# First attention: the turn of the last half row's probabilities moves ahead of the next half row's scores on TensorE

**Profiler page.** The page is one execution under the profiler, slowest core; times in us unless marked ns, Lnnn a source line. Parts: engine busy times, 40 slices in busy tenths (PEclk is TensorE's granted clock), DMA queues, the critical chain, the costliest instruction groups (busy, mean ns, idle before and its releaser), DMA issues.

```text
span 1775.3 us, 24278 instructions
## 1 busy us (share of the span) xinstructions
PE 1620.8 (91%) x8786; PEld 1332.8 (75%) x8786; DVE 1107.6 (62%) x1808; ACT 860.8 (48%) x1399; POOL 11.6 (1%) x36
## 2 busy tenths in 40 slices
PE   3999989899999999898679999798877799999998
PEld 1865548788888898777569999685665798979788
DVE  1436664754444456599945666686564578687795
ACT  3325545723232227687644444544332466556572
POOL 1000000000000000000000000000000000000000
PEclk9989999999999999999867999899897799999999
DMA  9268742423333322333323666443220289878792
GB/s 338 77 261 284 280 172 72 127 76 95 95 99 101 95 84 60 95 95 109 106 72 117 186 186 188 132 139 95 84 83 0 73 288 345 290 264 326 263 345 106
DMA packets 193627, 279.72 MB, mean 158 GB/s; under 512 B 12307, under 2 KB 111093, under 8 KB 187389
## 3 DMA queue, kind: packets, MB, share of 16 engines
q1 hardware_dynamic: 191888, 269.92, 45.7%
q0 software_dynamic: 1152, 8.39, 1.2%
q10 hardware_dynamic: 492, 0.18, 0.0%
HBM read 277.40 MB, written 1.05 MB: 157 GB/s over the span
## 4 chain that ended last, share of the span: by engine, by line
PE 72%; DVE 14%; ACT 8%; issue 3%; DMA 2%; ACTq 0%; SPq 0%; DVEq 0%; POOL 0%; POOLq 0%
PE bank L429 63%; DVE weights_lo L402 2%; PE bank L666 2%; ACT weights_hi L390 1%; PE bank L1240 1%; DVE work L2541 1%; PE bank L1224 1%; DMA work<-in_c_ctx_dram 1%; PE bank L1208 1%; DVE work L2578 1%; ACT act_hi L497 1%; DVE work L2588 1%; DVE x_and_ctx L2541 1%; DVE x_and_ctx L549 1%; ACT turn L501 1%
## 5 line engine op out<-in xcount | busy, mean ns | idle before, releaser
L402 DVE TENSOR_TENSOR weights_lo<-stage,weights_hi 128x1024 fp32r<-128x1024 f32 x332 | 394.3, 1220 | 82.5 <-ACT weights_hi L390 79.0
L390 ACT ACTIVATE weights_hi<-stage 128x1024 fp32r<-128x1024 f32 x332 | 337.3, 1055 | 157.4 <-PE bank L429 113.6
L429 PE MATMUL bank<-act_hi,weights_hi 128*128 128x256 f32 (+2 forms) x1072 | 345.5, 322 | 18.7 <-DVE weights_lo L402 9.6
L429 PE MATMUL bank<-act_lo,weights_hi 128*128 128x256 f32 (+2 forms) x1072 | 343.8, 321 | 0.0
L429 PE MATMUL bank<-act_hi,weights_lo 128*128 128x256 f32 (+2 forms) x1072 | 343.5, 320 | 0.0
L429 PEld LDWEIGHTS bank<-act_hi,weights_hi 128*128 128x128 f32 x1072 | 216.3, 202 | 33.8 <-DVE weights_lo L402 11.3
L429 PEld LDWEIGHTS bank<-act_lo,weights_hi 128*128 128x128 f32 x1072 | 216.2, 202 | 11.5
L429 PEld LDWEIGHTS bank<-act_hi,weights_lo 128*128 128x128 f32 x1072 | 216.1, 202 | 10.9
L429 PE MATMUL bank<-weights_hi,ff_hi 128*128 128x512 f32 x560 | 220.9, 395 | 1.9 <-DVE ff_lo L2755 1.9
L429 PE MATMUL bank<-weights_hi,ff_lo 128*128 128x512 f32 x560 | 220.4, 394 | 0.0
L429 PE MATMUL bank<-weights_lo,ff_hi 128*128 128x512 f32 x560 | 220.0, 393 | 0.0
(11 more groups left out here) (381 smaller groups left out, 2065.7 us busy)
## 6 DMA issues: line engine op xcount, KB each, us to landing
stage<-in_mlp_w_dram SPq DMA_DIRECT2D x128, 512.0 KB, 4.0
stage<-in_w_dram SPq DMA_DIRECT2D x96, 512.0 KB, 6.2
ada_rows_in<-in_ada_w_dram SPq DMA_DIRECT2D x40, 1024.0 KB, 5.3
x_and_ctx<-in_w_dram SPq DMA_DIRECT2D x48, 512.0 KB, 5.9
work<-in_w_dram SPq DMA_DIRECT2D x48, 512.0 KB, 6.2
stage<-in_w_in_dram SPq DMA_DIRECT2D x32, 512.0 KB, 4.2
stage<-in_lru_w_in_dram SPq DMA_DIRECT2D x20, 512.0 KB, 5.1
ada_rows_in<-in_ada_w_dram POOLq DMA_DIRECT2D x8, 1024.0 KB, 13.6
```

Of the source, the lines that this page charges most:

```text
L390: act.eng.activation(whi[u % NRING][:], landing(act, u)[:], ACT.Copy).then_inc(sem("hi_ready"), 1)
L402: dve.eng.tensor_tensor(wlo[u % NRING][:], landing(dve, u)[:], whi[u % NRING][:].bitcast(F32), ALU.subtract).then_inc(sem("lo_ready"), 1)
L429: m = pe.eng.matmul(ps, l, r, start=start and j == 0, stop=stop and j == 2, skip_group_check=True)
```

**Timings so far.**

| what | value |
|---|---|
| time, median of 3 runs (lowest to highest) | 1773.33 us (1772.99 to 1774.67) |
| profiled execution, its own time | 1777.02 us |
| its span in the trace | 1775.3 us |
| mean granted TensorE clock | 0.939 of full speed |
| busy: TensorE matmul, VectorE, ScalarE | 1620.8 us (91%), 1107.6 us (62%), 860.8 us (48%) |
| attention steps in the span | about 126 to 271 us |

**Reference program.**

```python
def banded_window_attention(q, k, v, k_ctx, v_ctx, sink):
    ...
    def one_block(args):
        qi, ki, vi, mi = args
        s_loc = jnp.where(mi, jnp.einsum('bqkgd,bskd->bkgqs', qi, ki), NEG_INF)
        s_ctx = jnp.einsum('bqkgd,bckd->bkgqc', qi, kc)
        p = jax.nn.softmax(jnp.concatenate([s_loc, s_ctx, sink_col], axis=-1), axis=-1)
        return (jnp.einsum('bkgqs,bskd->bqkgd', p[..., :n_loc], vi)
                + jnp.einsum('bkgqc,bckd->bqkgd', p[..., n_loc:n_loc + n_ctx], vc))

def context_attention(q_c, k_c, v_c, sink):
    ...
    s = jnp.einsum('bqkgd,bckd->bkgqc', qf, k_c.astype(f32))
    p = jax.nn.softmax(jnp.concatenate([s, sink_col], axis=-1), axis=-1)
    out = jnp.einsum('bkgqc,bckd->bqkgd', p[..., :C], v_c.astype(f32))
```

**Patch.** TensorE's loop over the steps h. The step's turn of half row h-1 is done first in the step, before the scores of h+1, before the modulation's columns and before the values; nothing else changes, and the other engines' programs stay as they are.

```diff
             scores(0)
             for h in range(34):
+                if 1 <= h < 33:
+                    turn_probs(h - 1)
                 if h < 31:
                     scores(h + 1)
                 if h - 1 in ADA_TURN:
@@ -1252,8 +1254,6 @@
                     spread_pe(pe, "g0a", colG, 2, [0, 1, 2, 3], ("gate_col", 1))
                 if h >= 3 and h % 2:
                     values((h - 3) // 2)
-                if 1 <= h < 33:
-                    turn_probs(h - 1)
                 if h < 32:
                     ada_pe(pe, 7, ADA_STEPS[h])
```

**Outcome.** Slower: a run takes 1.0% more time than it did.

| what | before | after |
|---|---|---|
| time, median of 4 runs (lowest to highest) | 1773.87 us (1772.99 to 1774.67) | 1792.04 us (1791.12 to 1792.97) |
| ratio of the times, 95% interval | | 1.0103 (1.0085 to 1.0120) |
| profiled execution, its own time / span | 1777.02 / 1775.3 us | 1791.12 / 1789.4 us |
| first scores to first matmul of the output projection, in the trace | 126.54 to 271.22: 144.7 us | 125.57 to 287.48: 161.9 us |

What follows compares the result with a forecast made beforehand. TensorE was taken to bound the first attention. About 8 us lost with four key tiles and 5 us with two gave 1773.3 + 13 = 1786 us, 1777 to 1798 in 8 of 10 cases.

Steps and rivals of the forecast that it cites:

- TensorE sets the pace of the attention before: First attention: TensorE busy for all of 10 us, 9.35 us per two half rows; the VectorE and ScalarE softmax loop needs 8.56.
- Late scores do no harm, late values do: VectorE reduces scores only one loop later; it copies values out before normalizing the next half row, already waiting 1.34 us once.
- The odd step goes to 6.1 us, the even one keeps 4.28 us: Four key tiles, normalization to normalization: turn 1.0, scores 1.1, values 1.9, two copies of 0.42, small operations 0.4, normalization 0.88.
- Eight pairs with four key tiles lose 8 us: Attention half rows with four key tiles: a pair takes 10.4 us where it took 9.35, about 8 us over eight pairs.
- Eight pairs with two key tiles lose 0.6 us each, 5 us in all: Attention pairs with half the columns: estimated 0.6 us each, 5 us, some hidden where TensorE already waits for weights.
- Nothing is given back behind the attention: Work behind the attention needs all of its output, so none of the 13 us loss returns later.
- The other side, ScalarE copies the probabilities earlier and the values come in time all the same: Attention: earlier turn shortens ScalarE's wait before its copies, values still in time; 1770 us. Faster by over 0.2%: chance 0.07.

**Why the kernel became 18 us slower, and where the prediction was short.**

The kernel went from 1773.9 to 1792.0 us because TensorE's turn of the last half row, which must wait for VectorE's division, was put ahead of the matmuls with V. VectorE copies their result out before it divides the next half row. Division, turn, scores, values, copies and the next division became one chain of 6.33 us in the odd steps with four key tiles, where VectorE and ScalarE by themselves need 4.28 us, and of 4.22 us instead of 3.05 us in most odd steps with two and no columns of the modulation. VectorE's wait for the values rose from 16.5 to 34.1 us, TensorE's wait for the division from 3.9 to 25.1 us. That it is the values was tried. With the turn first only in the steps without values the kernel took 1774.5 us, and only in the steps with values 1794.9 us. With the values moved ahead of the turn, and the turn still ahead of the scores, it took 1775.0 us. Each of these stands against 1774.4 us of the kernel before.

TensorE executed its queue in the order written, and that makes the step dear. In the step of 172.00 us ScalarE's copies ended at 172.55 us, so the scores and values had all they needed, and they still stood behind a turn whose division ended at 172.88 us. The turn, the scores and the values follow one another at 172.94, 174.07 and 175.13 us. The Trainium skill ("PSUM — Partial Sum Buffer", section "Engine vs sequencer instructions") says that "MATMULs start and complete in program order". The starts in this trace agree.

Point by point:

- *TensorE sets the pace of the attention before.* Right for the half rows with four key tiles: TensorE was busy for 59.59 us of 60, against 52.78 us after. With two key tiles it holds only in part, as said below.
- *Late scores do no harm, late values do.* Right, by the three runs named above. Not counted was that the modulation's columns, which VectorE also fetches ahead of its next division, come late too.
- *The odd step goes to 6.1 us, the even one keeps 4.28 us.* Nearly: 6.33 and 4.28 us. The sum had left out the two small matmuls that lay the mask under the scores; they start 0.2 us before the scores (173.87 and 174.07 us). An even step with the modulation's columns took 4.8 us instead of 4.5 us.
- *Eight pairs with four key tiles lose 8 us.* Measured: 10.3 us. The first step with values lost 2.05 us, since TensorE had not yet fallen behind there, and the six pairs behind it lost 8.25 us, 1.4 us each where 1.05 us was forecast.
- *Eight pairs with two key tiles lose 0.6 us each, 5 us in all.* This is the term that was sized wrong: they lost 8.8 us. It was scaled from the pairs with four key tiles. But before the change a pair with two key tiles and without the modulation's columns took 221.58 - 215.47 = 6.11 us, twice VectorE's and ScalarE's own 3.05 us: TensorE was not its limit. There the chain from division to division adds all of its excess, and the pair takes 234.10 - 226.83 = 7.27 us, 1.16 us more. The copies of 0.42 us and the small operations in the chain are as long for two key tiles as for four. The divisions in the chain of waits, before and then after:

```profile
215.47 0.62 DVE work L2404 x2
...
221.58 0.62 DVE work L2404 x2
```
```profile
226.83 0.62 DVE work L2404 x2
...
234.10 0.62 DVE work L2404 x2
```

Three pairs lost that much. The dearest pair lost 2.65 us. Its first half row takes 7.36 us in both kernels, since VectorE also splits weights of the output projection in it. The forecast had hoped that some of the loss would hide where TensorE waits for weights, but more was lost there than anywhere else in this part. Before, the values were finished ahead of this pause; after, they stand behind the turn that waits for the division of 264.28 us. TensorE had been idle for 5.08 us, its granted clock from 264 to 268 us was 0.60, and the 16 matmuls with V took 1.60 us instead of 1.09 us. So VectorE's copy waited 2.85 us (timeline of after):

```profile
267.15 1.60 PE L1240 MATMUL bank<-work 128*64 128x128 f32 x16
268.80 0.42 DVE L2429 CAST act_hi<-bank 128x256 fp32r<-128x256 f32 x1 [2.85 <-PE bank L1240]
```

- *Nothing is given back behind the attention.* Nearly: 1.9 us came back between the last division and the output projection.
- *The other side, ScalarE copies the probabilities earlier and the values come in time all the same.* It did not happen. ScalarE's copies had waited 13.5 us for the turns; after the change the same copies wait 16.6 us for the values (waits, before and then after):

```profile
ACT work L1927 <- PE bank L1224: 13.5, 12, 5.1
```
```profile
ACT work L1927 <- PE bank L1240: 16.6, 14, 2.0
```

The time forecast was 1786 us with a range of 1777 to 1798 us, so direction and mechanism held. The forecast loss of 13 us was too small by 5 us: 3.8 us more than forecast came from the pairs with two key tiles and 2.3 us from those with four, and 1.9 us came back. The last 1.0 us lies between the traces (17.2 us) and the medians (18.2 us).

The chain could also be opened at its other end, by letting VectorE copy the values one step later with TensorE's order as changed. That gave 1777.8 us, and the same edit to the kernel before gave 1769.4 us (each against its own kernel before: 1.0020 and 0.9975). So the order costs about 8 us, 5 to 11 by the intervals, even when no late value holds VectorE. The traces put this on the modulation's columns: VectorE waited 15.9 us for them with the turn first and 9.8 us with the old order, and the steps of four key tiles without columns took 4.28 us in both. With the values ahead of the turn the time was equal within the noise, but it is a balance: VectorE's waits for the columns rose from 6.8 to 14.7 us and those for the values fell from 16.5 to 10.1 us, and the attention in its trace was 2.8 us longer. In the changed kernel itself, where late values hold up everything, the waits for the columns are 8.0 us, so this cost cannot be added to the rest.

With the turn first in the steps with values alone, the attention was 3.8 us longer than with the full change. Two steps make up 3.2 us of it, and in the first of them the scores and values ran at a granted clock of 0.57 where the changed kernel had 1.00.

What stays open is how much of the columns' lateness comes from the turn ahead of them, and how much from TensorE's earlier waits for the division.

**What to carry to other kernels.**

On an engine that works in order, ask of every item what it waits for and who waits for the items behind it. An item that waits for another engine belongs behind all work that is ready, above all behind work that the same other engine consumes before it produces the next input (here the values, and the modulation's columns); otherwise two queues that overlapped become one chain. Add such a chain up from its own durations in each stage, and compare with that stage's own limit, rather than scaling from another stage. An equal time can be a gain and a loss together, so compare each wait as well as the total. Where two engines each seem to wait for the other, find the member of the circle that can move: here one line, the copies of the values one step later in the kernel before, gave 0.25%.

**What the runs showed of the hardware that was not expected.**

From 140 to 200 us TensorE was idle for 7.2 us in the changed kernel, 5.6 us of it in five stretches of 1.0 to 1.2 us, and its granted clock stayed at 1.00, the higher of its two levels, 2.4 GHz. In that stretch the loss is idle time alone: a 128x128 matmul of the turn took 0.27 us, as before.

Elsewhere the clock did fall. After TensorE had been idle for 5.08 us the granted clock was 0.60 from 264 to 268 us, and a turn of four matmuls took 1.11 us instead of 0.66 us. With the turn first only in the steps with values, TensorE was idle for 2.00 us up to 140.93 us, and the clock from 142 to 146 us was 0.57. In the same kernel it was idle for 2.16 us up to 174.39 us, and the clock from 174 to 180 us was 1.00. Here the length of one idle stretch alone does not tell whether the clock falls. A lower clock in the middle of the chain between two engines costs the whole program: in the one pair that lost 2.65 us, some 1.5 us are its work by an estimate: from the turn to VectorE's copy it took 3.85 us there (264.95 to 268.80) and 2.36 us at the full clock (253.37 to 255.73). The kernel before had a clock of 0.60 behind the same pause (248 to 252 us), but its values were already done, and its next division came after 3.05 us as usual.
